# Depthwise-convolution taps on TensorE: split products in place of fp32 products

## The diff under test

Each GLU tile that TensorE convolves is stored as a rounded half and its rest (`gs`), each tap weight likewise (`wt`); a tap gets two diagonal matrices, and the ring of matrices holds 11 taps where it held 22. A tap is now one product of 512 columns and one of 256. The two halves of the result are added by VectorE one after the other. ScalarE makes the first 12 matrix pairs of a pair of tiles in the loop of that pair's convolution and the last 6 at the head of the next.

```diff
-NDG = 22
+NDG = 11
...
-                nc.sbuf_tensor("dg", [P, NDG, P], F32) as dg, nc.sbuf_tensor("ident", [P, P], F32) as ident:
+                nc.sbuf_tensor("dg", [P, NDG, 2, P], F32R) as dg, nc.sbuf_tensor("ident", [P, P], F32) as ident:
...
 # TensorE, conv(pair, part, parts)
                 if part == 0:
-                    pe.wait_ge(glu_ready, pair + 1)
+                    pe.wait_ge(gs_ready, pair + 1)
...
                     pe.wait_ge(dg_ready, tap + 1)
-                    pe.matmul(O[:, pair % 2, 0:256], dg[:, tap % NDG, :], glu[:, bass.ds(pair * 2 + 1, 1), k:k + T],
-                              start=(k == 0), stop=(k == n - 1), skip_group_check=True).then_inc(dg_used, 1)
+                    w = dg[:, tap % NDG, :, :]
+                    pe.matmul(O[:, pair % 2, :], w[:, 0, :], gs[:, pair % 2, :, k:k + T],
+                              start=(k == 0), stop=False, skip_group_check=True)
+                    pe.matmul(O[:, pair % 2, 0:256], w[:, 1, :], gs[:, pair % 2, 0, k:k + T],
+                              start=False, stop=(k == n - 1), skip_group_check=True).then_inc(dg_used, 1)
...
 # ScalarE
-            def tap_matrices(pair, part, parts):
-                n = TAPS_PE[pair]
-                for k in range(part * n // parts, (part + 1) * n // parts):
+            def tap_matrices(pair, k0, k1):
+                for k in range(k0, k1):
                     tap = taps_upto(pair) + k
                     if tap >= NDG:
                         act.wait_ge(dg_used, tap + 1 - NDG)
-                    act.activation(dg[:, tap % NDG, :], ident[:, :], ACT.Copy,
-                                   scale=par_col((pair * 2 + 1) * CA + (CONV_A_W + k))).then_inc(dg_ready, 1)
+                    for j in range(2):
+                        r = act.activation(dg[:, tap % NDG, j, :], ident[:, :], ACT.Copy,
+                                           scale=wt[:, j, pair, k:k + 1].bitcast(F32))
+                    r.then_inc(dg_ready, 1)
+
+            def round_glu(pair):
+                if pair >= 2:
+                    act.wait_ge(conv_taken, pair - 1)
+                act.wait_ge(glu_ready, pair + 1)
+                copy(gs[:, pair % 2, 0, PAD_A:], glu[:, 2 * pair + 1, PAD_A:]).then_inc(gs_hi, 1)
...
             def glu_pair(c):
                 for q in range(8):
-                    tap_matrices(c - 1, q, 8)
+                    if q < 2 and c >= 2:
+                        tap_matrices(c - 2, TAPS_PE[c - 2] * (4 + q) // 6, TAPS_PE[c - 2] * (5 + q) // 6)
+                    elif q >= 2:
+                        n = TAPS_PE[c - 1]
+                        cut = (0, 0, 0, n // 12, n // 6, n // 4, n // 3, n // 2, 2 * n // 3)
+                        tap_matrices(c - 1, cut[q], cut[q + 1])
                     split(C_GLU + NSPL + 8 * c + q)
...
                 glu_gate(c)
+                round_glu(c)
...
             for s in range(NG):
+                if s == 0:
+                    tap_matrices(2, TAPS_PE[2] * 4 // 6, TAPS_PE[2])
                 if s < 4:
-                    tap_matrices(3, s, 4)
+                    tap_matrices(3, s * TAPS_PE[3] // 4, (s + 1) * TAPS_PE[3] // 4)
                 period(C_OUTB + 2 * s, 0, 2)
...
 # VectorE, end of glu_gate(c), and conv_end(pair)
+                dve.wait_ge(gs_hi, c + 1)
+                dve.tensor_tensor(gs[:, c % 2, 1, PAD_A:], glu[:, 2 * c + 1, PAD_A:],
+                                  gs[:, c % 2, 0, PAD_A:].bitcast(F32), ALU.subtract).then_inc(gs_ready, 1)
...
-                dve.tensor_tensor(second, second, O[:, pair % 2, 0:256].unsqueeze(1), ALU.add).then_inc(conv_taken, 1)
+                for j in range(2):
+                    dve.tensor_tensor(second, second, O[:, pair % 2, j * T:(j + 1) * T], ALU.add).then_inc(
+                        (conv_half, conv_taken)[j], 1)
```

More of the change, by code:

```diff
@@ L84 @@
 LAM_STEPS = 17
+NWT = max(TAPS_PE)
+assert 8 * 2 * T == 8 * (PAD_A + T) + 2 * XRP + 4 * (PAD_A + T) + 8 * NWT
 OUT_PIECES = ((0, 5), (5, 10), (10, 14), (14, 16))
@@ L146, in trunk @@
                 nc.sbuf_tensor("xrp", [P, 2, XRP], F32) as xrp, \
-                nc.sbuf_tensor("rest", [P, 8 * 2 * T - 8 * (PAD_A + T) - 2 * XRP], F32), \
+                nc.sbuf_tensor("gs", [P, 2, 2, PAD_A + T], F32R) as gs, \
+                nc.sbuf_tensor("wt", [P, 2, 4, NWT], F32R) as wt, \
                 nc.sbuf_tensor("rg", [P, 8, 2, T], F32) as rg:
@@ L219, in trunk @@
         ln_sum = sem("ln_sum")
+        wt_hi = sem("wt_hi")
+        wt_ready = sem("wt_ready")
+        gs_hi = sem("gs_hi")
+        gs_ready = sem("gs_ready")
         dg_ready = sem("dg_ready")
@@ L222, in trunk @@
         conv_taken = sem("conv_taken")
+        conv_half = sem("conv_half")
         xr_step = sem("xr_step")
@@ L285, in par_col, with taps_of_pe @@
             return params[:, bass.ds(c, 1)]
+        def taps_of_pe():
+            return params[:, CONV_A_W:CONV_A_W + 8 * CA].rearrange("p (c j k) -> p c j k", c=4, j=2)[:, :, 1, 0:NWT]
         def gain(n, t):
@@ L418, in _ @@
             pool.memset(glu[:, :, 0:PAD_A], 0.0)
+            pool.memset(gs[:, :, :, 0:PAD_A].bitcast(F32), 0.0)
             pool.memset(xrp[:, :, 0:PAD_B], 0.0)
@@ L951, in _ @@
             act.wait_ge(par_rest, 16)
+            copy(wt[:, 0, :, :], taps_of_pe()).then_inc(wt_hi, 1)
             act.activation(small[:, 0, :], params[:, LAMBDA:LAMBDA + 8], ACT.Abs).then_inc(lam_abs, 1)
@@ L1072, in glu_pair @@
                 glu_gate(c)
+                round_glu(c)
             act.wait_ge(rg_vec, 8)
+            act.wait_ge(wt_ready, 1)
+            round_glu(0)
             glu_pair(1)
@@ L1507, in _ @@
             decay_rates()
+            dve.wait_ge(wt_hi, 1)
+            dve.tensor_tensor(wt[:, 1, :, :], taps_of_pe(), wt[:, 0, :, :].bitcast(F32),
+                              ALU.subtract).then_inc(wt_ready, 1)
             assert steps[0] == LAM_STEPS
@@ L1626, in conv_end @@
                 dve.wait_ge(dg_used, taps_upto(pair + 1))
-                second = y[:, bass.ds(pair * 2 + 1, 1), :]
-                dve.tensor_tensor(second, second, O[:, pair % 2, 0:256].unsqueeze(1), ALU.add).then_inc(conv_taken, 1)
+                second = y[:, 2 * pair + 1, :]
+                for j in range(2):
+                    dve.tensor_tensor(second, second, O[:, pair % 2, j * T:(j + 1) * T], ALU.add).then_inc(
+                        (conv_half, conv_taken)[j], 1)
+                    if j == 0:
+                        dve.wait_ge(conv_half, pair + 1)
                 dve.wait_ge(conv_taken, pair + 1)
```

## The program it belongs to

```python
def conv_recurrent_mixer(hn, w_in, conv_a_w, conv_a_b, ln_a_g, ln_a_b, ...):
    u = hn @ w_in
    a_val, a_gate, xr, gr = jnp.split(u, [D_A, 2 * D_A, 2 * D_A + D_B], axis=-1)
    ya = a_val * jax.nn.sigmoid(a_gate)
    ya = causal_depthwise_conv(ya, conv_a_w, conv_a_b)      # 31 taps, 1024 channels
    ya = jax.nn.silu(layer_norm(ya, ln_a_g, ln_a_b))
    xr = causal_depthwise_conv(xr, conv_b_w, conv_b_b)
    yb = rg_lru(xr, ...) * jax.nn.gelu(gr)
    return jnp.concatenate([ya, yb], axis=-1) @ w_out
```

## Baseline

| | us |
|---|---|
| median of 3 runs | 2369.76 (2368.81 to 2373.4) |
| the profiled execution, its own time | 2369.46 |
| its span in the trace | 2367.6 |
| TensorE matmul busy | 2329.2 (98%) |
| VectorE busy | 1544.4 (65%) |
| ScalarE busy | 1253.0 (53%) |

### Profiler output for the unedited kernel

How to read it: one execution, slowest core, us unless ns; L and a number is a source line. 1 busy time by engine, 2 the same in 40 slices (tenths; PEclk the granted TensorE clock), 3 DMA queues, 4 the chain that set the end, 5 groups by cost and what they waited for, 6 DMA issues and landing times.

```text
span 2367.6 us, 39239 instructions
## 1 busy us (share of the span) xinstructions
PE 2329.2 (98%) x13706; PEld 2067.3 (87%) x13706; DVE 1544.4 (65%) x1882; ACT 1253.0 (53%) x1600; POOL 22.7 (1%) x31
## 2 busy tenths in 40 slices
PE   7999999999999999999999999999999999999997
PEld 6888998888888888888888888888888888888886
DVE  7789886556556556677766766765555555556676
ACT  6676565445435435555566666554444444445554
POOL 0001000000000000000000000000000000000000
PEclk9999999999999999999999999999999999999998
DMA  7669865655655655665655555566556556556553
GB/s 240 208 151 208 210 202 172 194 188 185 198 185 183 194 190 181 196 190 178 194 179 161 177 156 177 177 193 194 178 194 196 177 192 198 177 191 199 177 176 109
DMA packets 440763, 439.59 MB, mean 186 GB/s; under 512 B 13552, under 2 KB 438640, under 8 KB 440688
## 3 DMA queue, kind: packets, MB, share of 16 engines
q1 hardware_dynamic: 431952, 429.97, 57.4%
q0 software_dynamic: 8448, 8.39, 2.5%
q10 hardware_dynamic: 288, 0.23, 0.0%
HBM read 428.05 MB, written 2.10 MB: 182 GB/s over the span
## 4 chain that ended last, share of the span: by engine, by line
PE 88%; DVE 4%; DMA 4%; ACT 2%; issue 1%; DVEq 0%; SPq 0%; ACTq 0%
PE ps L447 53%; PE ps L453 27%; PE ps L445 2%; DMA spl<-raw 1%; DVE spl L1199 1%; PE ps L452 1%; DMA raw<-in_w_out 1%; ACT spl L773 1%; PE ps L488 1%; PE ps L490 1%; PE ps L489 1%; DMA raw<-in_w_in 1%; DVE y L1603 0%; DMA raw<-in_w_o 0%; PE O L609 0%
## 5 line engine op out<-in xcount | busy, mean ns | idle before, releaser
L1199 DVE TENSOR_TENSOR spl<-raw,spl 128x1024 fp32r<-128x1024 f32 x794 | 933.7, 1221 | 578.9 <-ACT spl L773 572.6
L773 ACT ACTIVATE spl<-raw 128x1024 fp32r<-128x1024 f32 x826 | 832.4, 1055 | 701.4 <-PE ps L453 601.5
L447 PE MATMUL ps<-XA,spl 128*128 128x512 f32 x3072 | 787.2, 393 | 16.5 <-DVE spl L1199 10.1
L447 PE MATMUL ps<-XB,spl 128*128 128x512 f32 x2784 | 711.5, 392 | 0.0
L447 PEld LDWEIGHTS ps<-XA,spl 128*128 128x128 f32 x3072 | 544.7, 189 | 102.1 <-issue 11.2
L447 PEld LDWEIGHTS ps<-XB,spl 128*128 128x128 f32 x2784 | 491.4, 188 | 75.5
L453 PEld LDWEIGHTS ps<-XA,spl 128*128 128x128 f32 x3072 | 435.4, 191 | 42.9
L453 PE MATMUL ps<-XA,spl 128*128 128x256 f32 x3072 | 444.2, 282 | 0.0
L453 PEld LDWEIGHTS ps<-XB,spl 128*128 128x128 f32 x2784 | 394.5, 191 | 39.0
L453 PE MATMUL ps<-XB,spl 128*128 128x256 f32 x2784 | 402.6, 281 | 0.0
L1235 DVE TENSOR_TENSOR tv<-cross,ps 128x512 f32<-128x512 f32 x189 | 128.7, 681 | 9.4 <-ACT cross L773 9.1
(11 more groups left out here) (181 smaller groups left out, 1232.7 us busy)
## 6 DMA issues: line engine op xcount, KB each, us to landing
raw<-in_w_up SPq DMA_DIRECT2D x256, 512.0 KB, 4.8
raw<-in_w_down SPq DMA_DIRECT2D x256, 512.0 KB, 5.2
raw<-in_w_qkv SPq DMA_DIRECT2D x96, 512.0 KB, 4.5
raw<-in_w_in SPq DMA_DIRECT2D x64, 512.0 KB, 4.9
raw<-in_w_gate SPq DMA_DIRECT2D x64, 512.0 KB, 4.6
raw<-in_w_out SPq DMA_DIRECT2D x32, 512.0 KB, 4.9
raw<-in_w_o SPq DMA_DIRECT2D x32, 512.0 KB, 4.6
spl<-raw POOLq DMA_DIRECT2D x16, 512.0 KB, 6.3
```

The source lines that it names most:

```text
L447: pe.matmul(ps[:, b + o, :], w[:, q, 0, c], x[:, kt, :, :], start=start, stop=False)
L773: return act.activation(out, in_, ACT.Copy, scale=scale)
L1199: dve.tensor_tensor(s[:, :, 1, :], raw[:, m % NRAW, :, :], s[:, :, 0, :].bitcast(F32), ALU.subtract).then_inc(lo_ready, 1)
```

## Timing with the edit

Change in run time: +0.75%.

The changed kernel takes 2387.77 us (median of 4 runs, 2386.4 to 2389.97) against 2369.49 us (4 runs) of the kernel before: a ratio of 1.0075, with a 95% interval of 1.006 to 1.009. It is slower by about 18 us.

What follows compares the result with a forecast made beforehand. It took TensorE, hardly idle from 150 to 260 us, to be held up by ScalarE's late matrices: stalls of 16 + 2 + 4, less 5.5 saved, less about 3 swallowed, make 13.5 us more. Forecast 2383 us, between 2376 and 2389.

Steps and rivals of the forecast that it cites:

- 5.5 us of cheaper products: TensorE, 150 to 260 us: three partial products per tap instead of fp32 passes save 0.08 us on each of 66 taps.
- some 3 us of waits that vanished: TensorE: the new stalls swallow about 3 us of its waits of before.
- The price of a tap: TensorE's convolution: a tap costs 0.35 us as three partial products, against about 0.43 us in fp32.
- The step that the last six matrices of a pair stand behind the GLU gate of the next pair: Next pair's loop: ScalarE makes them after sigmoid and rounding, until about 188 us for the first pair; TensorE asks earlier.
- one stall of 16 us behind the gate: First projection group after the first pair: TensorE stands some 16 us for the last six taps' matrices.
- 2 and 4 us at the other two pairs: Last taps of the second and third pairs: stalls of only 2 and 4 us, as VectorE has time to catch up.
- The 22 us of stalls: TensorE's waits for late matrices at the three pairs: 16 + 2 + 4 us.
- VectorE's added work vanishes in the delay: VectorE: four subtractions, four more additions of 0.42 us and waits for the rounding vanish in TensorE's delay.
- the other side: ScalarE's matrices run far enough ahead, no stalls form, all 5.5 us are kept: 2364 us; faster by over 0.2%: 3%.

## Looking back

### Why the prediction was right in its direction and size, and where it was not

The main cause of the 18.3 us: TensorE waits for diagonal tap matrices that ScalarE, working in order, makes too late, 17.2 us in the changed kernel against 1.2 us before, and behind those waits runs at half its clock, which costs about 7 us more. The 5.5 us of cheaper products and some 3 us of waits that vanished pay back a part. Runs show it from two sides: with only the first eleven of 66 matrix pairs made, the changed kernel takes 2375.5 us instead of 2387.8; with nothing but the new places of the matrices put into the kernel of before, that one takes 2380.0 us instead of 2370.0. The place is not all of it: with all matrices back in their old places the changed kernel still takes 2383.2 us. There are then still twice as many of them, with 12.6 us of waits, and TensorE also waits 5.2 us for VectorE right behind the convolution.

The price of a tap, forecast as 0.35 us instead of 0.43, was right: undisturbed taps follow in 0.35 us. The Trainium skill, "FP8 and Floating Point Precision", section "TensorE Precision Notes", says that a true fp32 product takes four passes through the array. An estimate from that: 256 columns at 2.4 GHz, four times over, make 0.43 us. The trace agrees with its 0.43 us a tap, shown as two records.

The step that the last six matrices of a pair stand behind the GLU gate of the next pair, where ScalarE waits for VectorE before its sigmoid, was right as a mechanism. For the first pair I had ScalarE pass the gate's sigmoid at about 181.5 us, round at about 183 and have the six pairs of matrices ready at about 188; it did so at 181.82, 183.21 and 188.08 us. TensorE took up the projection behind these taps at 189.04 us instead of 172.46, 16.6 us later, and I had put 16 us there.

What failed is what this time was made of. I had one stall of 16 us behind the gate, and 2 and 4 us at the other two pairs. Measured were 2.7, 0.9 and 4.4 us. TensorE came to the gate late already: it had waited 9.2 us in the first third of the same pair, which I had taken for undisturbed. There the loop makes no matrix in its first two steps, and ScalarE's new rounding waits 6.03 us for VectorE ahead of every matrix. The place counts for more than the rounding: in the kernel of before with nothing but the new places, which has no such rounding, 8.3 us of waits fell in this third, and in the changed kernel with the old places, which has it, 2.7 us.

When eleven matrix pairs were made ahead of that third, its 9.2 us were gone, but the twelfth matrix pair, made at the end of the loop as before, held TensorE up for 12.0 us, the gate came 3 us later and cost 5.9 us of waits instead of 2.7, and the time rose to 2390.9 us. So what is won at one late matrix is lost at the next. That the gate alone would have held TensorE for the 16 us, had nothing stood ahead of it, fits these times, but no run isolates it. The 22 us of stalls came near the 17.2 measured though a part was in the wrong place, and that is luck.

The step that was missing is the clock. I counted the waits at their length. Behind them the granted clock stood at 0.50, taps took 0.64 us and chunk stretches 1.28 instead of 0.70 us: about 7 us. The stalls were 4.8 us smaller than forecast, and the two errors cancel in part, which is luck too. That is why 2383 us came within 5 us of 2387.8. The rest is small: the stage starts 0.7 us later, and six taps of the second pair at ScalarE's pace of 0.59 us cost 1.4 us.

That VectorE's added work vanishes in the delay held for the changed kernel. That all 5.5 us would be kept without stalls, as I had it for the other side, did not hold. With one matrix a tap in the old places and only the products, the rounding and the additions new, the kernel took 2377.8 us, 7.8 more than before: TensorE came earlier to matrices that stand behind a weight load in ScalarE's order, waited 7.6 us for them in the profiled execution, and lost clock. And with no wait for matrices left at all it took 2378.2 us, 7.6 more than before, waiting 14.5 us for VectorE, part of that caused by the way the run made its matrices. Before the change the stage was level: from 200 to 265 us TensorE was busy for 62.8 of 65 us, VectorE for 62.9, and the mean busy share of the DMA engines was 0.96. That VectorE alone would eat the gain is what the traces suggest; no run isolates it.

### What to carry to other kernels

A cheaper instruction pays only as far as its operands are there earlier too: look up, for each operand, what stands ahead of its making in the producer's program order, and what that waits for. In a stage where several engines are level, compare the time at which one asks with the time at which the other can deliver, at every such meeting point from the first on, since a stall at one hides the next. Add to each stall of TensorE of some microseconds what the half clock costs on the work behind it.

### What the runs showed of the hardware that was not expected

Short waits are enough to lose clock. In the run with the split products, one matrix a tap and the old places, TensorE worked without a gap up to 227.6 us, waited 2.31 us, worked 1 us and waited 0.55 us; the products from 231.4 to 237.4 us then ran at half speed (a 256-column product every 0.21 us instead of 0.12). Over the changed kernel's stage the granted clock was 0.80 from 150 to 200 us. The kernel before had 1.00 there, with waits of at most 1.18 us, and kept 1.00 behind a wait of 1.90 us at 237 us.
